# Two transformer blocks on one core: feed-forwards and gates written out turn by turn, their first two chunks side by side with the rows, the result stored tile by tile

## The edit

The three kinds of loop become Python loops: each turn is written out, with constant waits. Marks are stored by turn, and a wait for the turn before turn 0 becomes no wait. In turn 0 of every up product, chunks 0 and 1 go through `pe_two`. The squares of the norm behind a down product wait for their own tile's turn. The result is stored in 8 transfers, each behind its own tile. All other `m.held(...)` wrappers are dropped, as in the lines below; `pe_two` itself stays as it was.

```diff
     def __init__(self, known):
-        self.known, self.strides = known
-        self.names, self.new_strides = {}, {}
-        self.value, self.loops, self.scope = {}, [], ""
-
-    def bind(self, nc, sems, passed):
-        self.nc, self.sems, self.passed = nc, sems, passed
-
-    def mark(self, sem, name):
-
-        self.value[sem] = self.value.get(sem, PRIME) + 1
-        self.names[self.scope + name] = (sem, self.value[sem], tuple(x[:2] for x in self.loops))
-        return self.sems[sem], 1
-
-    @contextmanager
-    def loop(self, eng, name, n):
-        before = dict(self.value)
-        with eng.Fori(0, n) as i:
-            self.loops.append((name, n, i))
-            yield i
-            self.loops.pop()
-        for sem in list(self.value):
-            step = self.value[sem] - before.get(sem, PRIME)
-            if step:
-                self.new_strides[name, sem] = step
-            self.value[sem] += (n - 1) * step
-
-    def count(self, sem, value):
-
-        self.by_register = not isinstance(value, int)
-        return sem, value
-
-    def held(self, wait):
-
-        if self.by_register:
-            wait.then_inc(self.passed, 1)
-
-    def at(self, sem, value, loops, back=0):
-        now = {name: i for name, _, i in self.loops}
-        for name, n in loops:
-            step = self.strides.get((name, sem), 0)
-            if name in now:
-                if step:
-                    value = now[name] * step + value
-            else:
-                value = value + (n - 1) * step
-        if back:
-            value = value - back * self.strides.get((loops[-1][0], sem), 0)
-        return value
+        self.known, self.names, self.value = known, {}, {}
+        self.scope, self.stream, self.now = "", "", 0
+
+    def bind(self, sems):
+        self.sems = sems
+
+    def of(self, stream, i, name):
+
+        return f"{stream}.{i}/{name}"
+
+    def turn(self, stream, i):
+        self.stream, self.now = stream, i
 
     @contextmanager
     def layer(self, l):
@@ -100,21 +62,26 @@
         yield l
         self.scope = ""
 
+    def mark(self, sem, name):
+        self.value[sem] = self.value.get(sem, PRIME) + 1
+        self.names[self.scope + name] = (sem, self.value[sem])
+        if self.stream:
+            self.names[self.scope + self.of(self.stream, self.now, name)] = (sem, self.value[sem])
+        return self.sems[sem], 1
+
     def done(self, name, back=0):
 
-        start = self.count(self.sems["pe"], PRIME)
-        if not self.known:
-            return start
-        name = self.scope + name if self.scope + name in self.known else name
-        sem, value, loops = self.known[name]
-        if back and not loops:
-            return start
-        return self.count(self.sems[sem], self.at(sem, value, loops, back))
+        if not self.known or back > self.now:
+            return self.sems["pe"], PRIME
+        full = self.scope + name
+        if self.stream:
+            turn = self.scope + self.of(self.stream, self.now - back, name)
+            full = turn if turn in self.known else full
+        sem, value = self.known[full if full in self.known else name]
+        return self.sems[sem], value
 
     def mine(self, sem):
-
-        loops = tuple(x[:2] for x in self.loops)
-        return self.count(self.sems[sem], self.at(sem, self.value.get(sem, PRIME), loops))
+        return self.sems[sem], self.value.get(sem, PRIME)
 
 
 def pack(w):
...
         if part is None:
             self.run(sp, s, one)
         elif part == "head":
+            self.run(sp, s, one, 0, 1)
+        else:
+            self.run(sp, s, one, 1)
+
+    def run(self, eng, s, one, first=0, after=None):
+        for i in range(first, s.passes if after is None else after):
+            self.m.turn(s.name, i)
             for j in range(s.body):
-                one(0, j)
-        else:
-            with sp.Fori(1, s.passes) as i:
-                for j in range(s.body):
-                    one(i, j)
-
-    def run(self, eng, s, one):
-        if s.passes == 1:
-            for j in range(s.body):
-                one(0, j)
-        else:
-            with self.m.loop(eng, s.name, s.passes) as i:
-                for j in range(s.body):
-                    one(i, j)
+                one(i, j)
+        self.m.turn("", 0)
 
...
         def up(i, j):
 
-            m.held(pe.wait_ge(*m.done(f"{nm}.{'mul' if j % 2 else 'silu'}{j // 2}", back=1)))
-            mc.pe_chunk(pe, self.up, i, j, mc.bank[j], mc.hh, mc.hl, tiles=None if j else tiles)
+            pe.wait_ge(*m.done(f"{nm}.{'mul' if j % 2 else 'silu'}{j // 2}", back=1))
+            if i == 0 and j < 2:
+                if j == 0:
+                    mc.pe_two(pe, self.up, mc.bank, mc.hh, mc.hl, 0, tiles)
+                return
+            mc.pe_chunk(pe, self.up, i, j, mc.bank[j], mc.hh, mc.hl)
         mc.run(pe, self.up, up)
-        m.held(pe.wait_ge(*m.done(f"{nm}.alo1", back=1)))
+        pe.wait_ge(*m.done(m.of(self.up.name, self.up.passes - 2, f"{nm}.alo1")))
         def down(i, j):
             o, part = divmod(j, 3)
             if part == 0:
-                m.held(pe.wait_ge(*m.done(f"{nm}.f{o}", back=1)))
+                pe.wait_ge(*m.done(f"{nm}.f{o}", back=1))
             if part == 2:
-                m.held(pe.wait_ge(*m.done(f"{nm}.alo1")))
+                pe.wait_ge(*m.done(f"{nm}.alo1"))
             mc.pe_chunk(pe, self.down, i, j, mc.bank[o], mc.ah[:, part * 8:, :], mc.al[:, part * 8:, :],
                         first=part == 0, last=part == 2)
...
-            m.held(pe.wait_ge(*m.done(f"{nm}.tap0{j}", back=1)))
-            mc.pe_chunk(pe, self.up, i, j, mc.bank[j], mc.hh, mc.hl, layer, tiles=None if j else tiles)
+            pe.wait_ge(*m.done(f"{nm}.tap0{j}", back=1))
+            if i == 0 and j < 2:
+                if j == 0:
+                    mc.pe_two(pe, self.up, mc.bank, mc.hh, mc.hl, layer, tiles)
+                return
+            mc.pe_chunk(pe, self.up, i, j, mc.bank[j], mc.hh, mc.hl, layer)
         mc.run(pe, self.up, up)
-        m.held(pe.wait_ge(*m.done(f"{nm}.alo1", back=1)))
+        pe.wait_ge(*m.done(m.of(self.up.name, self.up.passes - 2, f"{nm}.alo1")))
         def down(i, j):
...
-            before = (lambda k: f"L0.l.ff.f{max(k - 4, 0)}") if l else (lambda k: f"p4.x{k}")
+            before = (lambda k: "L0." + m.of("l.ff.down", k // 4, f"l.ff.f{k % 4}")) if l else (lambda k: f"p4.x{k}")
...
-                    m.held(pe.wait_ge(*m.done("gate.lo", back=1)))
+                    pe.wait_ge(*m.done(m.of(gates.name, gates.passes - 2, "gate.lo")))
...
-            m.held(sp.wait_ge(*m.done("L1.layer.end" if second else "p4.x7")))
-            sp.dma_start(out.rearrange("(k p) t -> p k t", p=P), mc.x[:, :, :]).then_inc(mc.stored, 16)
-            sp.wait_ge(mc.stored, 16)
+            for k in range(KD):
+                sp.wait_ge(*m.done("L1." + m.of("l.ff.down", k // 4, f"l.ff.f{k % 4}") if second else f"p4.x{k}"))
+                sp.dma_start(out[k * P:k * P + P, :], mc.x[:, k, :]).then_inc(mc.stored, 16)
+            sp.wait_ge(mc.stored, 16 * KD)
```

More of the change, by code:

```diff
@@ L208, in need @@
         for name in names:
-            self.m.held(eng.wait_ge(*self.m.done(name)))
+            eng.wait_ge(*self.m.done(name))
     def alias(self, name, shape, dt, offset):
@@ L269, in pool_stream @@
                 one(0, j)
-        elif head:
+        else:
             for j in range(head, s.body):
                 one(0, j)
[L273 to L278, removed]
+            self.run(pool, s, one, 1)
     def chunk_ready(self, eng, s, i, j, layer=0):
-        self.m.held(eng.wait_ge(*self.m.count(self.chunk_done, s.number(i, j, layer) + (PRIME + 1))))
+        eng.wait_ge(self.chunk_done, s.number(i, j, layer) + (PRIME + 1))
     def pe_tile(self, pe, s, j, k, bank, hi, lo, first, last):
@@ L305, in pe_two @@
                 if k == 0:
-                    self.m.held(pe.wait_ge(*self.m.count(self.lo_made, s.number(0, 0, layer) + (PRIME + 1))))
-                self.m.held(pe.wait_ge(*self.m.done(tiles(k))))
+                    pe.wait_ge(self.lo_made, s.number(0, 0, layer) + (PRIME + 1))
+                pe.wait_ge(*self.m.done(tiles(k)))
                 ins = self.pe_tile(pe, s, 0, k, banks[0], hi, lo, k == 0, k == KD - 1)
@@ L322, in rms_act @@
             if ready is not None:
-                m.held(act.wait_ge(*m.done(ready(k))))
+                act.wait_ge(*m.done(ready(k)))
             if landed is not None and k % 2 == 0:
@@ L334, in rms_pe @@
         for k in range(KD):
-            m.held(pe.wait_ge(*m.done(f"{nm}.sq{k}")))
+            pe.wait_ge(*m.done(f"{nm}.sq{k}"))
             for t in range(NT):
@@ L339, in rms_pe @@
             x.then_inc(*m.mark("pe", f"{nm}.sum{k}"))
-        m.held(pe.wait_ge(*m.done(f"{nm}.rows")))
+        pe.wait_ge(*m.done(f"{nm}.rows"))
         for t in range(NT):
@@ L442, in pe @@
         for x in self.q_ready:
-            m.held(pe.wait_ge(*m.done(x)))
```

(55 more changed lines are left out.)

225 lines of the change are left out of this document (112 added, 113 removed).

## What the kernel has to compute

```python
def _swiglu(x, w_gate, w_up, w_down):            # first block: ff1 and ff2
    return (jax.nn.silu(x @ w_gate) * (x @ w_up)) @ w_down

def _conv_glu_ffn(h, w_up, w_conv, b_conv, w_down):   # second block: l.ff, two layers
    u = _causal_dwconv(h @ w_up, w_conv, b_conv)      # three taps over time
    a, g = jnp.split(u, 2, axis=-1)
    return (a * jax.nn.silu(g)) @ w_down

f = _swiglu(_rmsnorm(x, ffn1_pre_g), ffn1_w_gate, ffn1_w_up, ffn1_w_down)
x = x + 0.5 * _rmsnorm(f, ffn1_post_g)
...
merged = jax.nn.sigmoid(gate_a) * ya + jax.nn.sigmoid(gate_b) * yb
x = x + _rmsnorm(merged @ w_out, mix_post_g)
f = _swiglu(_rmsnorm(x, ffn2_pre_g), ffn2_w_gate, ffn2_w_up, ffn2_w_down)
x = x + 0.5 * _rmsnorm(f, ffn2_post_g)
```

## Where the time went without the edit

| what | before |
| --- | --- |
| median of 3 runs | 2757.78 us (2756.84 to 2758.02) |
| profiled execution, its own time and its span | 2757.11 us, 2755.3 us |
| PE busy | 2612.4 us (95%) |
| DVE, ACT, GpSimd (POOL) busy | 984.0, 1126.6, 1056.8 us |
| instruction queue q8 | 91 packets, 1.49 MB |
| 150 to 175 us (ff1, up), matmuls begun | 112, PE busy 25.00 us |
| 875 to 900 us (start of ff2), PE busy, granted clock | 13.49 us, 0.53 |
| 1875 to 1900 us (l.ff, up to down), PE busy, granted clock | 22.43 us, 0.93 |

### Its profile

The page is one execution under the profiler, slowest core; times in us unless marked ns, Lnnn a source line. Parts: engine busy times, 40 slices in busy tenths (PEclk is TensorE's granted clock), DMA queues, the critical chain, the costliest instruction groups (busy, mean ns, idle before and its releaser), DMA issues.

```text
span 2755.3 us, 47478 instructions
## 1 busy us (share of the span) xinstructions
PE 2612.4 (95%) x16832; PEld 2109.2 (77%) x16832; DVE 984.0 (36%) x1704; ACT 1126.6 (41%) x1672; POOL 1056.8 (38%) x570
## 2 busy tenths in 40 slices
PE   7999989998997999997999999999999999999998
PEld 5888867687885888885779678887877887788876
DVE  4333121303223444204564623341037454333300
ACT  4222232526443444324522745553254345555521
POOL 3444433343442444442422234443433314344443
PEclk9999989999998999998999899999999999999999
DMA  6555423120331555422220023333332101233332
GB/s 214 183 185 195 143 73 130 62 88 26 95 105 51 198 190 198 138 91 93 84 69 4 1 79 97 91 91 92 96 116 77 48 3 32 77 98 92 89 92 78
DMA packets 78143, 273.19 MB, mean 99 GB/s; under 512 B 8640, under 2 KB 9408, under 8 KB 77888
## 3 DMA queue, kind: packets, MB, share of 16 engines
q1 hardware_dynamic: 78016, 271.40, 31.0%
HBM read 269.27 MB, written 2.10 MB: 98 GB/s over the span
## 4 chain that ended last, share of the span: by engine, by line
PE 85%; DVE 6%; ACT 4%; issue 2%; POOL 2%; ACTq 0%; DMA 0%; DVEq 0%; SPq 0%; POOLq 0%
PE bank L286 23%; PE bank L287 22%; PE bank L288 22%; PE bank L1486 4%; PE bank L1737 3%; POOL w_lo L265 2%; PE bank L766 1%; PE bank L1760 1%; PE bank L768 1%; PE bank L767 1%; DVE tmp L988 1%; PE bank L1339 1%; PE bank L679 1%; PE bank L478 1%; PE bank L681 1%
## 5 line engine op out<-in xcount | busy, mean ns | idle before, releaser
L265 POOL TENSOR_TENSOR w_lo<-raw,w_hi 128x1024 fp32r<-128x1024 f32 (+2 forms) x406 | 945.2, 2328 | 1414.4 <-PE bank L288 952.4
L286 PE MATMUL bank<-h_hi,w_hi 128*128 128x512 f32 x2112 | 836.9, 396 | 38.6 <-DVE h_lo L393 16.8
L287 PE MATMUL bank<-h_lo,w_hi 128*128 128x512 f32 x2112 | 829.4, 393 | 0.0
L288 PE MATMUL bank<-h_hi,w_lo 128*128 128x512 f32 x2112 | 828.8, 392 | 0.0
L256 ACT ACTIVATE w_hi<-raw 128x1024 fp32r<-128x1024 f32 x408 | 427.3, 1054 | 460.7 <-PE bank L288 406.7
L286 PEld LDWEIGHTS bank<-h_hi,w_hi 128*128 128x128 f32 x2112 | 400.3, 190 | 146.2 <-issue 27.5
L288 PEld LDWEIGHTS bank<-h_hi,w_lo 128*128 128x128 f32 x2112 | 400.4, 190 | 84.5
L287 PEld LDWEIGHTS bank<-h_lo,w_hi 128*128 128x128 f32 x2112 | 400.8, 190 | 80.6 <-issue 0.5
L286 PE MATMUL bank<-hidden_hi,w_hi 128*128 128x512 f32 x704 | 280.0, 398 | 5.2 <-POOL w_lo L265 5.2
L287 PE MATMUL bank<-hidden_lo,w_hi 128*128 128x512 f32 x704 | 279.6, 397 | 0.0
L288 PE MATMUL bank<-hidden_hi,w_lo 128*128 128x512 f32 x704 | 279.4, 397 | 0.0
(11 more groups left out here) (406 smaller groups left out, 2961.5 us busy)
## 6 DMA issues: line engine op xcount, KB each, us to landing
ada<-in_ada SPq DMA_DIRECT2D x96, 512.0 KB, 4.6
raw<-in_ff_up SPq DMA_DIRECT2D x88, 512.0 KB, 5.8
raw<-in_l.ff_up SPq DMA_DIRECT2D x88, 512.0 KB, 3.6
raw<-in_l_fm SPq DMA_DIRECT2D x36, 512.0 KB, 3.6
raw<-in_ff_down SPq DMA_DIRECT2D x32, 512.0 KB, 3.6
raw<-in_l.ff_down SPq DMA_DIRECT2D x32, 512.0 KB, 3.6
raw<-in_l_wo SPq DMA_DIRECT2D x16, 512.0 KB, 3.6
raw<-in_ff_down SPq DMA_DIRECT2D x16, 384.0 KB, 3.1
```

The lines of the kernel that those rows point to most:

```text
L265: pool.tensor_tensor(self.wlo[lo][:, 0:kt * P], self.raw[slot][:, 0:kt * P], self.whi[slot][:, 0:kt * P].bitcast(F32), ALU.subtract).then_ ...
L286: pe.matmul(bank[:, :], wh[:, b], hi[:, k, :], start=first, stop=False)
L287: pe.matmul(bank[:, :], wh[:, b], lo[:, k, :], start=False, stop=False)
L288: return pe.matmul(bank[:, :], wl[:, b], hi[:, k, :], start=False, stop=last)
```

## Forecast, written ahead of the run

The prediction took TensorE, busy 95% of the span, as the bound, with gains only at the seams: 11 + 8 + 3 + 1 + 5 = 28 us of 2757.8, so 2730 us, range 2717 to 2743.

## On the chip

The kernel now needs 1.3% less time.

The changed kernel takes 2722.88 us (median of 4 runs, 2719.59 to 2726.61), beside 2757.9 us for the kernel before on the same chip: a ratio of 0.9873, 95% interval 0.9862 to 0.9885. The profiled execution took 2723.53 us, its span is 2721.7 us, so 33.6 us of span have gone.

A forecast was written before the change was run, and what follows sets the result against it.

The forecast's parts named there:

- Steady turns: Later turns: short TensorE waits for w_lo, laid to seven hand-overs with register arithmetic, should go without it; 3 us.
- Step from up to down: Convolutional feed-forwards: TensorE's 2.6 us wait before the down product, plus half clock behind it, goes; 8 us for two layers.
- Starts: Feed-forward starts: turn 0 waits for tile 0 only; 4.3 and 3.3 us plain, 1.6 us each convolutional, 11 us.
- Store: End of kernel: result stored by tile leaves only 256 KB after the work, not one 2 MB transfer; 5 us.
- Gates: Start of the gates: a gain of 1 us.
- The way to the slower side: 51 more streamed turns on every engine, each costing TensorE 0.8 us of instruction waiting: 41 us, giving 2771 us; slower 0.03.

## Looking back

### Why the prediction was right, and where it was not

The forecast was 2730 us (2717 to 2743), 28 us less than before; measured were 2722.88 us, and by the traces the span is 33.6 us shorter. Direction and range held, but two of its terms were badly sized, in opposite directions (6.4 us too small and 3.0 us too large), so that the sum is nearer than its parts.

- **Main cause of the gain.** 23 of the 33.6 us were won in the two convolutional feed-forwards, where three delays of TensorE went: a chain longer than two chunks in every turn (9.4 us), a wait at the step from up to down (8.7 us), a late start (5.1 us). The rest is the store (5.8 us), ff1 and ff2 (2.9 us) and the gates (1.7 us).

- **Steady turns: forecast 3 us, measured 9.4 us.** This step failed. The forecast took the sum of the listed waits for `w_lo` in the convolutional up products and named register arithmetic as their cause. But a turn of 96 matmuls took 22.3 us in the loop and 21.76 us written out, 0.5 us more, and the list shows less than half of it (1.9 of 5.0 us in layer 0). The last matmul ahead of the pause is recorded as 0.39 us long though matmuls start 0.23 us apart, so the first 0.16 us of a pause counts as busy, and the first matmul behind it holds up the next by 0.08 us. The chain behind it had a second part, too, which the forecast did not see: in the loop ScalarE loaded a table twice a turn, one of them in the chain from the end of a turn to the `w_lo` that the third chunk of the next turn needs. Counted from the start of that next turn, this chain took 11.1 us before, over the 10.9 us of two chunks, and 8.2 us after; 1.28 us of the difference is a table load, about 1.7 us shorter hand-overs. With two loads a turn put back into the kernel without loops and nothing else, the chain took 9.7 us and the up products kept their 242.6 and 242.2 us. With 1.3 us of copies added to that, the chain took 11.0 us, the up products 3.6 us more each, and the kernel 2730.24 us. So the shorter hand-overs, which the forecast named, were enough by themselves, and the loads cost TensorE time only on top of the long ones: the sum went over the limit. What failed is the size of the term. That the long hand-overs without the loads would have fitted as well (8.2 + 1.7 = 9.9 us) is worked out from the trace and was not run.

Timeline of that chain in the kernel before, on ScalarE from the tap to the copy of the weights, then `w_lo` on GpSimd and the pause on TensorE, whose turn began at 1748.53 us (start us, us):

```profile
1749.10 0.78 ACT L969 ACTIVATE tmp<-bank,layer_columns 128x512 f32<-128x512 f32 x1 [2.08 <-PE bank L288]
1752.05 0.63 ACT L973 ACTIVATE tmp<-tmp 128x512 f32<-128x512 f32 x1 [2.18 <-DVE tmp L988]
1753.91 0.63 ACT L975 ACTIVATE hidden_hi<-tmp 128x512 f32 x1 [1.23 <-DVE tmp L993]
1754.57 1.28 ACT L256 ACT_TABLE_LOAD   x1
1755.86 1.06 ACT L256 ACTIVATE w_hi<-raw 128x1024 fp32r<-128x1024 f32 x1
...
1757.27 4.89 POOL L265 TENSOR_TENSOR w_lo<-raw,w_hi 128x1024 fp32r<-128x1024 f32 x2 [6.00 <-ACT w_hi L256]
...
1759.18 0.39 PE L288 MATMUL bank<-h_hi,w_lo 128*128 128x512 f32 x1
1759.82 0.47 PE L286 MATMUL bank<-h_hi,w_hi 128*128 128x512 f32 x1 [0.25 <-POOL w_lo L265]
1760.12 0.40 PE L287 MATMUL bank<-h_lo,w_hi 128*128 128x512 f32 x1
```

(The first of the two `w_lo` ends at 1759.67 us.)

The same chain in the kernel after, where the turn began at 1739.52 us and TensorE does not pause:

```profile
1739.72 0.78 ACT L933 ACTIVATE tmp<-bank,layer_columns 128x512 f32<-128x512 f32 x1 [3.71 <-PE bank L244]
1742.17 0.63 ACT L937 ACTIVATE tmp<-tmp 128x512 f32<-128x512 f32 x1 [1.67 <-DVE tmp L952]
1743.62 0.63 ACT L939 ACTIVATE hidden_hi<-tmp 128x512 fp32r<-128x512 f32 x1 [0.81 <-DVE tmp L957]
1744.16 1.04 ACT L217 ACTIVATE w_hi<-raw 128x1024 fp32r<-128x1024 f32 x1
...
1745.28 2.41 POOL L226 TENSOR_TENSOR w_lo<-raw,w_hi 128x1024 fp32r<-128x1024 f32 x1 [3.05 <-ACT w_hi L217]
```

From tap to weight copy it is 6.76 us before and 4.44 us after: one table load less, and waits of 1.67 and 0.81 us in place of 2.18 and 1.23.

- **Step from up to down: forecast 8 us, measured 8.7 us.** The step held: "one turn earlier" of the loop's count landed on the first tap of the last up chunk, though the profile named `w_lo` as what ended the wait. With that wait written back into the kernel without a loop, TensorE again stood idle before the first down matmul, for 1.93 us, and was released by that tap, while the `w_lo` made at that moment was not done before 0.6 us later; the kernel took 2727.99 us, and each layer lost 2.1 us by the trace. The other half of the old cost did not come back: each wait was 0.6 us shorter, as the tap came sooner in the kernel without loops, and the clock did not fall. From 1875 to 1900 us the granted clock was 0.93 before and is 1.00 now, and the down products are 1.5 and 1.6 us shorter.

- **Starts: forecast 11 us, measured 8.0 us, wrongly shared out.** That the loop waited for a mark made before it, the copy of row tile 5, was read correctly: ff1 starts at 19.57 instead of 24.79 us. The step that failed is the size for ff1 and ff2, 7.6 us forecast and 2.9 measured, and the link in it is what takes the start back. In ff1, 1.5 us goes at once. The forecast let the first two chunks end near 32 us, five tile products behind the last rows; the third begins at 33.57 us (37.26 before), mostly because TensorE runs at half clock until 25.4 us, for 5.8 us and not for 3.2 us as before. Then 2.0 us more go at the head of turn 1: its weights are queued behind four transfers for the modulation (ada). The forecast looked at `w_lo` of the third chunk only. With the weights of turn 1 issued ahead of these transfers the kernel took 2719.05 us, the wait for `w_lo` at the head of turn 1 was gone, and the up products of ff1 and ff2 became 3.0 and 2.0 us shorter. The convolutional ones gave 5.1 us instead of 3.2. There, chunks side by side matter more than the earlier start: with one chunk beside the rows they lost 2.1 and 2.5 of these 5.1 us, while ff1 and ff2 gained 1.7 and 0.8 us (2725.15 us in all).

- **Store: forecast 5 us, measured 5.8 us.** From the last matmul's end to the end of the span it was 9.05 us and is 3.23 us: the last 256 KB land in 2.0 us, the whole 2 MB took 7.3 us. Gates: 1 us forecast, 1.7 measured.

- **The way to the slower side did not come.** The forecast feared 0.8 us of waiting for instructions in each of 51 added turns. The instruction queue q8 grew from 91 to 134 packets, and in ff1 and ff2, whose chains did not make TensorE wait, a turn takes 21.76 us in both kernels. In the loop of ff2 ScalarE loaded tables twice a turn as well, and TensorE kept its pace: there loads and register waits cost it nothing.

### What to carry to other kernels

Compare the length of one steady turn with its count of matmuls times the undisturbed pace: a list of waits shows only a part of what a short wait costs in every turn, and a chain that is 0.2 us too long for its buffers can be shortened at any link. Here the shorter hand-overs were enough, with the table loads left in (9.7 us). In a loop, ask what "one turn earlier" means in the first turn: it may be a mark made before the loop, and then the profile names whichever releaser happened to come last. When a start is made earlier, look at once at what the next turn needs and in which queue it stands, since that queue can take the whole gain back.

### What the runs showed of the hardware

- In the program with loops ScalarE loaded a table twice in every turn of the up products of ff2 and of both layers, about 22 in each product, while in the kernel without loops the same calls came with one in each: 117 loads in all before, 39 after, 1.28 us each. The loop of ff1, with the same calls as that of ff2, had one load in the whole up product; why is not shown. The Trainium skill, ScalarE: Activation LUTs, section "What ACT_TABLE_LOAD costs", gives about 1283 ns for the load, which the trace bears out, and 2.66 us for a whole switch with its drain. In the run with the loads put back, tap to weight copy took 5.96 us (1738.80 to 1744.76) instead of 4.44 us: 1.5 us for the load and the tiny square root together. Here the measurement decides.

- A product on VectorE with two operands in SBUF was held up by GpSimd's `w_lo` work. In ff1 of the changed kernel one of two equal products ran beside GpSimd and took 3.41 us, a later one took 1.22 us:

```profile
33.74 3.02 POOL L226 TENSOR_TENSOR w_lo<-raw,w_hi 128x1024 fp32r<-128x1024 f32 x1 [0.31 <-PE bank L244]
...
34.44 3.41 DVE L789 SCALAR_TENSOR_TENSOR ada<-ada,silu_c 128x1024 f32<-128x1024 f32 x1
...
39.77 1.22 DVE L789 SCALAR_TENSOR_TENSOR ada<-ada,silu_c 128x1024 f32<-128x1024 f32 x1
```

By the Trainium skill, SBUF — State Buffer, section "Who interferes with whom", a VectorE instruction with two SBUF inputs contends with a GpSimd instruction that reads SBUF; the trace agrees (3.41 against 1.22 us, and 3.02 instead of 2.40 us for `w_lo`). Side-by-side chunks bring two such `w_lo` right behind each other. In the run with one chunk the two products took 1.30 and 1.22 us and the queue of transfers moved on 2.8 us sooner (35.47 instead of 38.26 us). That this contention is why one chunk was better in ff1 and ff2 fits these rows but was not tried by itself.

- An idle time of 1.93 us left TensorE's granted clock at 1.00, full speed, while 2.57 us at the same seam came with 0.93 over the stretch around it, from 1875 to 1900 us, a mean of its two levels. Before the longer one TensorE also had a pause in every turn, which the kernel with the shorter one had not; which of the two matters was not tried.
